# Sample heads' keys turned through four PSUM banks with later steps moved into the loop, and 64-feature scores in two passes of 128 rows

**Profiler page.** The page is one execution under the profiler, slowest core; times in us unless marked ns, Lnnn a source line. Parts: engine busy times, 40 slices in busy tenths (PEclk is TensorE's granted clock), DMA queues, the critical chain, the costliest instruction groups (busy, mean ns, idle before and its releaser), DMA issues. The chain is left out here.

```text
span 3204.8 us, 52061 instructions
## 1 busy us (share of the span) xinstructions
PE 2956.4 (92%) x20666; PEld 2771.0 (86%) x20666; DVE 1574.9 (49%) x2761; ACT 994.8 (31%) x2263; POOL 950.0 (30%) x662
## 2 busy tenths in 40 slices
PE   6997987789999999999999998787899999999998
PEld 6996763569999999999999877546799999999998
DVE  3336675553344444444451576657443444444443
ACT  4334564443311111111233265545332111111111
POOL 3112443324323223222331153503143223222320
PEclk9998989789999999999999998878899999999999
DMA  5120020003311111111211201000143111111111
GB/s 163 39 69 23 3 67 1 1 14 121 135 52 46 46 39 46 45 39 52 76 49 45 71 2 59 10 0 1 34 135 121 46 39 46 45 39 52 40 52 55
DMA packets 181286, 161.87 MB, mean 51 GB/s; under 512 B 17268, under 2 KB 168348, under 8 KB 180892
## 3 DMA queue, kind: packets, MB, share of 16 engines
q1 hardware_dynamic: 181148, 160.02, 16.1%
HBM read 129.97 MB, written 30.13 MB: 50 GB/s over the span
## 5 line engine op out<-in xcount | busy, mean ns | idle before, releaser
L2316 PE MATMUL bank_b<-x_hi,fwhi 128*128 128x352 f32 x2112 | 689.9, 327 | 5.7 <-POOL fwlo L2272 5.7
L2316 PE MATMUL bank_b<-x_hi,fwlo 128*128 128x352 f32 x2112 | 688.1, 326 | 0.0
L2316 PE MATMUL bank_b<-f_lo,fwhi 128*128 128x352 f32 x2112 | 686.3, 325 | 0.0
L2272 POOL TENSOR_TENSOR fwlo<-raw,fwhi 128x1024 fp32r<-128x1024 f32 x132 | 321.5, 2436 | 578.1 <-ACT fwhi L2397 568.5
L2316 PEld LDWEIGHTS bank_b<-x_hi,fwhi 128*128 128x128 f32 x2112 | 399.2, 189 | 7.0 <-POOL fwlo L2272 6.3
L2316 PEld LDWEIGHTS bank_b<-f_lo,fwhi 128*128 128x128 f32 x2112 | 401.5, 190 | 0.0
L2316 PEld LDWEIGHTS bank_b<-x_hi,fwlo 128*128 128x128 f32 x2112 | 398.2, 189 | 0.6
L2505 DVE TENSOR_TENSOR fx<-fx,bank_b 128x352 f32<-128x352 f32 x528 | 275.7, 522 | 242.3 <-PE bank_b L2346 242.3
L2346 PE MATMUL bank_b<-fuhi,fwhi 128*128 128x352 f32 x1056 | 343.7, 325 | 4.8 <-DVE fulo L2499 4.5
L2346 PE MATMUL bank_b<-fulo,fwhi 128*128 128x352 f32 x1056 | 345.1, 327 | 0.0
L2346 PE MATMUL bank_b<-fuhi,fwlo 128*128 128x352 f32 x1056 | 344.5, 326 | 0.0
(11 more groups left out here) (438 smaller groups left out, 6129.8 us busy)
## 6 DMA issues: line engine op xcount, KB each, us to landing
raw<-in_w_ffn_up SPq DMA_DIRECT2D x88, 512.0 KB, 3.9
raw<-in_w_ffn_down SPq DMA_DIRECT2D x44, 512.0 KB, 3.6
wraw<-in_w_in SPq DMA_DIRECT2D x18, 984.0 KB, 5.5
xs<-x_between SPq DMA_DIRECT2D x16, 528.0 KB, 3.9
x_between<-xs SPq DMA_DIRECT2D x16, 528.0 KB, 2.6
fx<-x_between SPq DMA_DIRECT2D x2, 4224.0 KB, 13.1
raw<-in_w_out SPq DMA_DIRECT2D x16, 512.0 KB, 5.2
x_between<-fx SPq DMA_DIRECT2D x3, 1408.0 KB, 6.1
```

The lines of the kernel that those rows point to most:

```text
L2272: pool.tensor_tensor(self.wlo[:, r], self.raw[:, o % 2], self.whi[:, r].bitcast(F32), ALU.subtract)\
L2316: last = pe.matmul(bank[:, first_bank + t, 0:TN], w[:, role, c, :], x[:, c, self.cols(t)], start=(c == 0 and m == 0), stop=(c == DC - 1 an ...
```

**Starting point.**

| | before |
|---|---|
| median of three runs | 3204.96 us |
| the profiled execution's own time | 3206.59 us |
| its span | 3204.8 us |
| busy: TensorE / VectorE / ScalarE / GpSimd | 2956.4 / 1574.9 / 994.8 / 950.0 us |
| in layer 0: FoX prompt heads | about 267 to 402 us |
| SWA prompt heads | about 402 to 475 us |
| latents and samples | about 476 to 585 us |
| MLA prompt heads | about 594 to 680 us |

**Task.**

```python
def _dense_attention(q, k, v, qpos, kpos, frame_causal, fq=None, fk=None):
    ...
        s = jnp.einsum('bqhd,bkhd->bhqk', qb, k, preferred_element_type=jnp.float32) * scale
        if fk is not None:
            s = s + jnp.swapaxes(fqb[0], 1, 2)[..., :, None] - jnp.swapaxes(fk, 1, 2)[..., None, :]
        ...
        s = jnp.where(allowed, s, NEG_INF)
        p = jax.nn.softmax(s, axis=-1)
        return jnp.einsum('bhqk,bkhd->bqhd', p.astype(v.dtype), v)
...
    y_fox = _dense_attention(f_q, fk_all, fv_all, qpos, kpos, True, F[:, P:], F).reshape(B, T, FOX_W)
    ...
        y_swa = _swa_banded(s_q, s_k, s_v, slopes, sinks)
    ...
    kv = (ckv_all @ p['w_mla_ukv']).reshape(B, S, MLA_HEADS, MLA_NOPE + MLA_V)
    k = jnp.concatenate([kv[..., :MLA_NOPE], jnp.broadcast_to(kr_all[:, :, None, :], (B, S, MLA_HEADS, MLA_ROPE))], axis=-1)
    k = _rmsnorm(k, p['g_mla_k'])
    y_mla = _dense_attention(q, k, kv[..., MLA_NOPE:], qpos, kpos, False).reshape(B, T, MLA_W)
    g = p['g_mix_out']
    y = jnp.concatenate([_rmsnorm(y_fox, g[:FOX_W]),
                         _rmsnorm(y_swa, g[FOX_W:FOX_W + SWA_W]),
                         _rmsnorm(y_mla, g[FOX_W + SWA_W:])], axis=-1)
    return y @ p['w_out'], (f_k, f_v, f_logf, swa_k_new, swa_v_new, ckv, kr)
```

**Modification.** FoX and SWA scores take two passes over 128 rows: high keys and low keys lie one above the other in one tile, against the high query written twice; the second pass has the low query against the high keys, and FoX's two gate rows beside them. For this ScalarE writes one more copy per tile (SWA) or two (FoX). Fewer rows are cleared, all of them by GpSimd.

In the stage of latents and samples, the 13 turned key pieces go through four banks in turn instead of one, three pieces to a step before that step's projection; the later pieces of the sample heads move to earlier steps, the probabilities' transposes use two banks, and the sample's products with the values, the placing of their results and part of the sums of squares move from behind the loop into it.

In the MLA prompt heads, GpSimd's scaling of the sample's keys is cut into eight pieces, one behind each of the first eight low parts.

```diff
 class MixedNorm:
...
-            pool.tensor_tensor(v, v, inverse, ALU.mult).then_inc(self.keys_done, 1)
...
+            if n < QT:
+                v, inverse = self.keys
+                pool.wait_ge(self.lo_done, self.pieces0 + n + 1)
+                pool.tensor_tensor(v[:, n], v[:, n], bcast(inverse[:, n, :], [P, MLAH, MQK], 2), ALU.mult)\
...
 def attend_prompt(...):
-        qT = [T("qT" + n, [96, RQ, 2, P], F32R) for n in ("hi", "lo")]
-        kT = [T("kT" + n, [96, 2, 2, SEQ], F32R) for n in ("hi", "lo")]
+        stacked = kdim == HD
+        depth = P if stacked else kdim
+        qT = [T("qT" + n, [depth, RQ, 2, P], F32R) for n in ("hi", "lo")]
+        kT = [T("kT" + n, [depth, 2, 2, SEQ], F32R) for n in ("hi", "lo")[0:1 if swa else 2]]
+        k_rest = kT[-1]
...
-                                for j, (x, y) in enumerate(((0, 0), (0, 1), (1, 0))):
-                                    last = pe.matmul(bank[:, 0:n], qT[x][:, r % RQ, e, :],
-                                                     kT[y][:, p % 2, e, f + a:f + a + n],
-                                                     start=(j == 0), stop=(j == 2 and not diag))
+                                passes = [(qT[0], kT[0]), (qT[1], k_rest)] if stacked else \
+                                    [(qT[x], kT[y]) for x, y in ((0, 0), (0, 1), (1, 0))]
+                                for j, (q, kk) in enumerate(passes):
+                                    last = pe.matmul(bank[:, 0:n], q[0:depth, r % RQ, e, :],
+                                                     kk[0:depth, p % 2, e, f + a:f + a + n],
+                                                     start=(j == 0), stop=(j == len(passes) - 1 and not diag))
...
-                    act.activation(kT[0][0:kdim, p % 2, :, i * P:(i + 1) * P], psX[0:kdim, 1], ACT.Copy)\
-                       .then_inc(x_hi, 1)
+                    last = act.activation(kT[0][0:kdim, p % 2, :, at], psX[0:kdim, 1], ACT.Copy)
+                    if stacked:
+                        last = act.activation(qT[0][HD:P, r % RQ, :, :], psX[0:HD, 0], ACT.Copy)
+                    if fox:
+                        last = act.activation(k_rest[0:HD, p % 2, :, at], psX[0:HD, 1], ACT.Copy)
+                    last.then_inc(x_hi, 1)
...
 class SampleHeads:
...
     def bank_free(self, pe, n):
-        if n:
-            pe.wait_ge((self.act_out, self.dve_out)[(n - 1) % 2], self.outs(n, (n - 1) % 2))
+
+        if n == self.PROBS:
+            pe.wait_ge(self.queries_out, TT)
+        elif n > self.PROBS:
+            self.taken(pe, n - 1, n % 2)
+        elif n >= 4:
+            self.taken(pe, n - 3, n % 2)
...
 def latents_and_samples(...):
...
                 for m in range(KT):
+                    if m < 4:
+                        for n in range(3 * m, 3 * m + 3):
+                            smp.turn_fox_keys(pe, n)
                     project(m)
...
-                    if m < 6:
-                        smp.turn_fox_keys(pe, 2 * m)
-                        smp.turn_fox_keys(pe, 2 * m + 1)
...
+                    elif m == 11:
+                        smp.mix_fox(pe, 0)
+                    elif m == 12:
+                        smp.turn_probs(pe, PROBS + 4)
+                        smp.turn_probs(pe, PROBS + 5)
+                        smp.mix_fox(pe, 1)
...
+                    elif m == 14:
+                        smp.mix_swa(pe)
+                        smp.mix_fox(pe, 2)
+                    elif m == 15:
+                        mixed.sums(pe, prompt_banks, 0, 3)
+                mixed.sums(pe, prompt_banks, 3, PROMPT)
                 pe.wait_ge(x_out, KT)
                 pe.wait_ge(k_out, KT)
-                mixed.sums(pe, (psX, psK))
+                mixed.sums(pe, sample_banks, PROMPT, PROMPT + 2)
```

More of the change, by code:

```diff
@@ L382, in pool_squares, with sums @@
                     own.after(pool.tensor_tensor(acc, acc, sq, ALU.add))
-    def sums(self, pe, banks):
-        for n, (g, a, z) in enumerate(self.parts):
+    def sums(self, pe, banks, first, end):
+        for n in range(first, end):
+            g, a, z = self.parts[n]
             pe.wait_ge(self.pool_steps, self.steps0 + 5 * (n + 1))
@@ L390, in sums, with scalar_logs @@
                       start=True, stop=True).then_inc(self.summed, 1)
-    def scalar_logs(self, act, banks):
-        for n, (g, a, z) in enumerate(self.parts):
+    def scalar_logs(self, act, banks, first, end):
+        for n in range(first, end):
+            g, a, z = self.parts[n]
             act.wait_ge(self.summed, self.sums0 + n + 1)
@@ L1067, in attend_prompt @@
         (cleared, loaded, row_in, x_done, x_hi, x_lo, scored, maxed, expd, normed, turned, t_low, t_high, mixed,
-         y_done, dve_steps, inverted, pool_normed, dve_cleared) = (sem[n] for n in ("clr", "ld", "row", "x", "xh", "xl", "s", "m", "e", "n", "t", "tl",
-                                                "th", "o", "y", "d", "iv", "pn", "dc"))
+         y_done, dve_steps, inverted, pool_normed) = (sem[n] for n in ("clr", "ld", "row", "x", "xh", "xl", "s", "m", "e", "n", "t", "tl",
+                                                "th", "o", "y", "d", "iv", "pn"))
         ident = k.const[:, C_ID:C_ID + P]
@@ L1099, in _ @@
                     for p in range(pairs):
-                        if p == 1:
-                            sp.wait_ge(cleared, 5)
+                        if p < 2:
+                            sp.wait_ge(cleared, 2 + p)
                         if p >= 2:
@@ L1115, in _ @@
             def _(pool):
[L1118 to L1123, removed]
+                if stacked:
+                    pool.memset(qT[1][HD:P].bitcast(F32), 0.0).then_inc(cleared, 1)
+                    pool.wait_ge(cleared, 1)
+                if fox:
+                    for b in range(2):
+                        pool.memset(k_rest[HD:P, b].bitcast(F32), 0.0).then_inc(cleared, 1)
+                        pool.wait_ge(cleared, b + 2)
+                    pool.memset(qT[1][HD:HD + 2].bitcast(F32), 1.0).then_inc(cleared, 1)
+                    pool.wait_ge(cleared, 4)
                 for n, (j, w) in enumerate(shared):
@@ L1156, in _ @@
                         pe.wait_ge(x_lo, r + 1)
[L1157 to L1161, removed]
+                        if stacked and m == 0:
+                            pe.wait_ge(cleared, 4 if fox else 1)
                         if fox:
@@ L1275, in low_part @@
                     at = slice(i * P, (i + 1) * P)
[L1276 to L1281, removed]
+                    k_lo = kT[0][HD:P, p % 2, :, at] if stacked else kT[1][0:kdim, p % 2, :, at]
+                    dve.tensor_tensor(k_lo, psX[0:kdim, 1], kT[0][0:kdim, p % 2, :, at].bitcast(F32), ALU.subtract)\
+                       .then_inc(x_lo, 1)
                 for r in range(AHEAD):
@@ L1430, in place_gates @@
         const, n = self.k.const, self.GROUPS * P
-        dve.wait_ge(self.dve_out, self.outs(self.SWA_KEYS, 1))
+        self.taken(dve, self.SWA_KEYS, 1)
         dve.tensor_copy(self.lb[0:32, :], const[0:32, C_SEL:C_SEL + n])
@@ L1441, in outs, with taken, bank @@
         return (n + 1 - parity) // 2
-    def bank_free(self, pe, n):
-        if n:
-            pe.wait_ge((self.act_out, self.dve_out)[(n - 1) % 2], self.outs(n, (n - 1) % 2))
+    def taken(self, eng, n, parity):
+        eng.wait_ge((self.act_out, self.dve_out)[parity], self.outs(n, parity))
+    def bank(self, n):
+        if n < self.PROBS:
+            return self.psS[:, n % 4 - 1, :].rearrange("p (t n) -> p t n", n=P) if n % 4 else self.psT
+        return self.psQ[:, :].rearrange("p (t n) -> p t n", n=P) if n % 2 else self.psT
+    def bank_free(self, pe, n):
+        if n == self.PROBS:
[4 more added lines that the diff above has]
+            self.taken(pe, n - 3, n % 2)
     def turn_fox_keys(self, pe, n):
         u, a, z = self.FOX_KEYS[n]
+        psT = self.bank(n)
         self.bank_free(pe, n)
@@ L1459, in turn_fox_keys @@
                 src, rows = self.proj[0:DEC, QT, O_FK + P * u:O_FK + P * (u + 1)], P
-            last = pe.transpose(self.psT[0:rows, t - a, 0:r], src, self.k.const[0:r, C_ID:C_ID + r])
+            last = pe.transpose(psT[0:rows, t - a, 0:r], src, self.k.const[0:r, C_ID:C_ID + r])
         last.then_inc(self.turned, 1)
@@ L1465, in take_fox_keys @@
         eng.wait_ge(self.turned, n + 1)
-        new = a == QT
+        new, psT = a == QT, self.bank(n)
         if u == "f":
@@ L1496, in score_fox @@
         pe.wait_ge(self.q_done, 2)
-        self.bank_free(pe, self.SWA_KEYS)
-        pe.wait_ge(self.act_out, self.outs(self.SWA_KEYS, 0))
+        self.taken(pe, self.SWA_KEYS, 0)
+        self.taken(pe, self.SWA_KEYS, 1)
         if g:
@@ L1513, in score_swa @@
         pe.wait_ge(self.q_done, 1)
-        pe.wait_ge(self.act_out, self.outs(self.SWA_KEYS + 1, 0))
+        self.taken(pe, self.PROBS, 0)
         if g:
@@ L1577, in turn_probs @@
             old, pr = self.OLD, self.probs(True, g)
```

(150 more changed lines are left out.)

45 lines of the change are left out of this document (23 added, 22 removed).

**Effect.** Run time went down by 1.7%.

The changed kernel takes 3153.61 us (median of four runs, 3149.36 to 3157.75) beside 3204.82 us for the kernel before (3199.98 to 3217.92): a ratio of 0.9831, with a 95% interval from 0.9812 to 0.9849, or 51 us less. The profiled executions span 3204.8 and 3155.9 us, 48.9 us apart.

The account below looks back on a forecast made before the run. TensorE was taken to set the pace in FoX, VectorE to be nearly always busy in SWA, and the latents tail to stand behind its loop. 7 + 1 + 13 = 21 us per layer, 42 for two, gave 3163 us (3140 to 3186).

Parts of the forecast that it names:

- 7 from the FoX scores: FoX heads: dropping one pass of three removes 12.4 us of TensorE per layer; 7 counted, as engines wait in program order.
- 1 from SWA: SWA heads: VectorE nearly always busy, TensorE's dropped pass (about 5 us) mostly hidden; 1 us gained per layer.
- 13 from the latents stage: Latents stage: products and most sums move into the loop, bank waits go; 13 of 17 us counted per layer.
- nothing from the key scaling: Cut of the key scaling: lies on GpSimd, off the path, so it gains nothing.
- both mechanisms: Latents stage: products and most sums move into the loop, and TensorE's 10.5 us wait for its one bank goes.
- 17 us off the work behind the loop: Latents stage: of 29.5 us behind the loop, only ScalarE's logarithm and exponent and VectorE's scaling stay, about 12 us.
- 10 us of moved work against 10.5 us of bank waits: Latents loop: carries some 10 us more TensorE work, loses 10.5 us of waits for one bank, part already covered.
- 8 of its 17 us per layer: Dropped score pass: TensorE loses 12.4 us in FoX and about 5 in SWA; 7 and 1 counted as gain.
- The step that failed in FoX: FoX heads: 48 added copies, 18 us, take ScalarE to about 95 us, still below TensorE's 105.
- the copies were said to fit: SWA heads: ScalarE's 24 added copies, 6 us at its mean of 0.26, fit.
- its strongest way to the other side: Copy chain holds engines up 0.8 us at 48 tiles, loop waits eat tail's gain: about 3240 us; slower: 0.03.

**Why the forecast of the whole was right and its terms were not.**

The time, 3153.61 us, lies in the forecast range of 3140 to 3186, and about 10 us below the forecast of 3163. The forecast had 21 us per layer: 7 from the FoX scores, 1 from SWA, 13 from the latents stage, nothing from the key scaling. Measured, all of it came from the last two: the FoX and SWA stages together grew by 4.3 us over both layers instead of losing 16, the latents stage lost 41.9 instead of 26, and the MLA stage 7.0 instead of nothing. That the whole came out about 10 us from the forecast is luck, as these misses offset each other.

**The main cause of the outcome.** The latents stage lost 41.9 us over both layers, because TensorE's work that stood alone behind its loop moved into it and the loop no longer waits for one bank. Putting only the products and sums back behind the loop cost 14.7 us (3168.31), going back to one bank for the keys alone 14.7 us (3168.29), and both together 37.4 us (3190.99); with both back the stage is as long as in the kernel before (239.4 against 240.3 us in two layers). The forecast named both mechanisms, but reckoned with 17 us off the work behind the loop and, from 10 us of moved work against 10.5 us of bank waits that were covered in part, with some 4 us more in the loop: 13 per layer; 22.7 and 19.2 were measured. Both terms were mis-sized. From the start of the loop's last projection to the stage's end it took 41.1 us before and 20.0 to 20.3 after, so 21 us came off; the loop ahead of it went from 76.3 to 74.6 us in layer 0 and from 81.9 to 83.5 in layer 1.

The clock enters into what a wait or a moved product costs. With one bank the waits sum to 6.8 us, but the stage of layer 0 grew by 12.9: TensorE's idle time grew by 6.0 and its busy time for the same work by 6.9, as the granted clock fell to half around the waits (a projection of 1.46 us took 2.93 right after two of them). Layer 1 grew by 4.0: 7.5 more of idle time, and 3.5 less of busy time, since its clock then stayed full later in the loop, with 1.90 us for the first pair of products against 3.52. The moved work lengthened the loop of layer 0 by 8.2 us (66.4 without it, 74.6 with it): the first two pairs of products ran there at the full clock, 1.90 and 2.00 us for 16, and the third pair at half, 3.67, which is what all three took behind the loop. In layer 1 the same work lengthened the loop by 16.6 us (66.9 to 83.5): the clock fell to half ahead of the first pair, and all three took 3.5 to 3.7. That work in the gaps runs at twice the speed thus held for two of the six pairs.

**The dropped score pass** was forecast to bring 8 of its 17 us per layer in FoX and SWA, as TensorE was said to set the pace in FoX. It brought nothing: with the three passes put back the kernel took 3151.51 us against 3153.61. The pass itself is worth 16 us or more (two passes without ScalarE's extra copies, which leave products out of the scores, took 3132.07, 19.4 us less than three passes), but the 72 copies per layer cost 21.5 us in the two layers. The step that failed in FoX is the one that set ScalarE's 95 us against TensorE's 105 and found room: it compared busy totals. These came out at 93 and 110 of 134 us, so ScalarE was not full, but VectorE's subtraction waits for the last copy of its tile and stands in VectorE's program order ahead of the next maxima. VectorE's wait for these copies grew from 5.9 to 16.0 us as its wait for scores fell from 21.7 to 9.6. The forecast had this as its strongest way to the other side; it priced it at 38 us per layer, and about 11 came. In SWA, where VectorE was called the limit and the copies were said to fit, the stage grew by 2.7 us in each layer, and the copies alone cost 5 to 7. They were put at 6 us by ScalarE's mean of 0.26; each took 0.38, 9.0 us in sum. VectorE's wait for ScalarE's high parts grew there from 3.7 to 11.9 us, but without the copies it still was 9.2, so in SWA that wait alone doesn't explain their cost.

**The cut of the key scaling** was forecast at nothing, since GpSimd is off the path. But its one instruction of 5.49 us held up a VectorE instruction beside it: that one took 4.69 us in the kernel before and 1.20 after the cut. Scaling the keys in one instruction again cost 4.8 us in the whole (3158.37; the runs of the two kernels overlap) and 2.9 and 2.7 us in the two MLA stages, which took 97.2 and 97.1 us; in the six kernels with eight pieces they took 92.6 to 94.8. The long instruction also put off GpSimd's other work, and what that cost was not measured by itself. The Trainium skill (GPSIMD Engine Reference, section 1, Specifications) states that GpSimd shares its interfaces to SBUF with VectorE, with contention for VectorE instructions in a 2-port perf mode or with two SBUF inputs. The trace fits this, with 4.69 us for an instruction from SBUF to SBUF, while VectorE's maximum out of PSUM, also beside the long instruction, kept its 0.82 us; which mode the slowed one ran in the trace doesn't show.

**What stays open.** One profile of a stage scatters: in five kernels with the same FoX code it took 132.1 to 135.5 us, so a single stage difference under 3 us proves little here, and the scores are judged by the runs. The four us by which the unchanged rest differs between the two executions before and after were not looked into. A version that lets VectorE start after the first two copies wasn't tried, so the cost of the wait and that of ScalarE's added time are not told apart. Why the clock falls earlier in layer 1's latents stage than in layer 0's is not shown either.

**What to carry to other kernels.**

Ask of a dropped instruction what the in-order engine behind it will wait for next: an added copy that fits into an engine's idle total can still cost time if another engine's next step is released by it; here some 25 us of copies per layer cost about 11. Short waits of TensorE can cost more than they last when the clock falls with them: here 6.8 us of waits cost one layer 12.9 us, and the other 4.0. Work that stands alone behind a loop is worth moving into it, but count it at both clock levels: it lengthened the loop by 8.2 us in one layer and 16.6 in the other. And look at long GpSimd instructions even off the path, for what VectorE does beside them: with the same scaling in eight pieces the stage was 2.7 to 2.9 us shorter.

**What the runs showed of the hardware.**

The same stage of the same kernel ran 9.2 us longer in layer 1 than in layer 0 (103.8 and 94.6 us) with nearly the same waits. In both, TensorE waited 2.6 us for a copy of ScalarE about half way. After it the clock fell to half in layer 1; in layer 0 it stayed full for some 13 us more. Windows of the changed kernel around that wait, layer 0 and then layer 1:

```profile
510.00:540.00 30.00, 25.12 (x116) 12.85 (x114) 22.68 (x57) 18.95 (x54) 0.00 (x0) 1.00 0.00 1
2057.30:2087.30 30.00, 26.69 (x99) 14.40 (x98) 19.99 (x49) 15.16 (x43) 0.00 (x0) 0.82 0.00 1
```

In layer 1 the 16 value products of the first pair took 3.52 us against 1.90 in layer 0, so equal code with an equal wait ahead of it can stand at either level. This is no chance of one execution: in the four kernels with this stage's code, layer 0 took 93.8 to 96.5 us and layer 1 103.4 to 103.8. With one bank for the keys, where the same wait of 2.6 us stands in both layers, the products ran in 1.90 us in layer 1 too, and the stage took 107.5 and 107.8 us. The Trainium skill (TensorE: Matmul & The Clock Gate, Part 1) states that the gate which follows TensorE's activity has two states only, 1.2 and 2.4 GHz. The windows agree: the stretch of layer 0 above reads 1.00, ten us of products at half speed, in the kernel that has them behind the loop again, read 0.50, and the 0.82 of layer 1 stands for a stretch in which the level changes.
